# A decoder trunk on one core: V rows weighed singly, and a depthwise convolution with four taps of 32 channels on the partitions

## The diff under test

`weigh` is called in every slot for one V tile, not in every second slot for two. The four products of a slot go to one quarter of the array, where before the products of two tiles, on two quarters, alternated in pairs of halves.

The convolution keeps four shifted copies of the gated rows on the partitions (4 taps x 32 channels), so 8 runs of 4 taps cover the 31 taps. VectorE makes the 128x32 weights, 16 at a time, and TensorE makes 64 products of 128x32 by 128, on its four quarters in turn, in four portions (slots 32.2, 36.2, 40.2, 44.2); then the result is turned back. The gate product is written four times over by VectorE, 8 transposes take the place of 2, and block 0 takes the same way as the others. The 62 diagonals of ScalarE and the 62 products of a block are gone.

```diff
-CONV_STEPS = CC * TAPS
-TAP_SLOTS = -(-CONV_STEPS // TAP_STEP)
+CG = 8
+TAP_ROWS = 4
+TAP_RUNS = 8
+TAP_PARTS = 4
+TAPS_MADE = (30.6, 34.6, 38.6, 42.6)
+TAPS_SLOT = (32.2, 36.2, 40.2, 44.2)
...
-                if m:
-                    yield b + 29.2
-                    taken(act, ("wd", TB * l))
-                    diagonals(0, TAP_STEP)
...
+                yield b + 45.2
+                bank = full(act, ("ca", m))
+                for n in range(CC):
+                    e = f(conv_out[:, n, :], bank[:, n * P:(n + 1) * P], ACT.Identity, bias=cols[:, 9 + n:10 + n])
+                e.then_inc(out_of(("ca", m)), 1)
...
-                v.tensor_tensor(a_, a_, proj[:, O_CONV + CONV:O_CONV + 2 * CONV], ALU.mult).then_inc(s["glu_ready"], 1)
+                if l:
+                    full(dve, ("rb", m))
+                a_, b_ = [proj[:, lo:lo + CONV].rearrange("p (g c) -> p g c", g=CG) for lo in (O_CONV, O_CONV + CONV)]
+                for r in range(TAP_ROWS):
+                    e = v.tensor_tensor(glu[:, :, r * QUAD:(r + 1) * QUAD], a_, b_, ALU.mult)
+                e.then_inc(s["glu_ready"], 1)
...
             def convolution(m, b):
-                if m == 0:
-                    yield from first_convolution(b)
+                for part in range(TAP_PARTS):
+                    yield b + TAPS_MADE[part]
+                    if part == 0:
+                        taken(dve, ("wd", m // TB * TB))
+                    if part:
+                        dve.wait_ge(s["taps_used"], (TAP_PARTS - 1) * m + part)
+                    v.tensor_tensor(taps, over(channel_mask, TAP_RUNS // 2 * TAP_ROWS), each(wdT[:, part, :], QUAD),
+                                    ALU.mult).then_inc(s["taps_made"], 1)
...
-                bank = fill(("glu", m))
-                for n in range(CC):
-                    e = tr(bank[:, n * P:(n + 1) * P], proj[:, O_CONV + n * P:O_CONV + (n + 1) * P], ident)
-                filled(e, ("glu", m))
+                for n in range(2):
+                    bank = fill((f"glu{n}", m))
+                    for j in range(4):
+                        e = tr(bank[:, j * P:(j + 1) * P], glu[:, 4 * n + j, :], ident)
+                    filled(e, (f"glu{n}", m))
...
+                    pe.wait_ge(s["taps_made"], TAP_PARTS * m + part + 1)
+                    for j in range(TAP_RUNS // 2):
+                        run = part % 2 * (TAP_RUNS // 2) + j
+                        for q in range(4):
+                            e = mm(bank[q * QUAD:(q + 1) * QUAD, n * P:(n + 1) * P], taps[:, 4 * j + q, :],
+                                   hc[:, 4 * n + q, TAP_ROWS * run:TAP_ROWS * run + P],
+                                   start=run == 0, stop=run == TAP_RUNS - 1, tile_position=(0, q * QUAD))
...
-                    pe.wait_ge(s["diag_ready"], q + 1)
-                    mm(conv[:, n * P:(n + 1) * P], hc[:, n, k:k + P], cdiag[:, q % DIAGS, :],
-                       start=False, stop=False).then_inc(s["diag_used"], 1)
...
-                    if g >= 0 and p % 2:
-                        weigh(g, (p - 1, p))
+                    if g >= 0:
+                        weigh(g, (p,))
```

More of the change, by code:

```diff
@@ L60 @@
 C_PICKROW = C_COLUMN + PER_QUAD * QUAD
-C_END = C_PICKROW + 2
+C_CHANNEL = C_PICKROW + 2
+C_END = C_CHANNEL + QUAD
 Z_IDX, Z_COEF = 448, 448 + RUNS
@@ L201, in bank_uses @@
                 (5, 6, "xa"), (6, 7, "xb"), (8, 23, "p0 p1 p2"), (24, 24.5, "ra rb" if l else ""), (25, 26, "sq sk"),
-                (27, 28, "cn"), (28, 29, "glu" if t else "glu wd"), (30, 30.5, "q0 q1"), (31, 32, "kv0 kv1"),
-                (TAP_SLOT if m else 51.4, 53.3, "cv"), (36, 36.5, "hq0 hq1"), (37, 38, "hk0 hk1"), (39, 40, "s0 s1"),
+                (27, 28, "cn"), (28, 29.6, "glu0 glu1" if t else "glu0 glu1 wd"), (30, 30.5, "q0 q1"), (31, 32, "kv0 kv1"),
+                (TAPS_SLOT[0], 45.4, "ca"), (51.4, 53.3, "cv"), (36, 36.5, "hq0 hq1"), (37, 38, "hk0 hk1"), (39, 40, "s0 s1"),
                 (41, 42, "s2 s3" if t else "s2"), (43, 44, "s4 s5" if t else ""), (54.2, 54.9, "cr"), (55.6, 56.7, "pw"),
@@ L276, in build @@
         rows3 = sb("rows3", [P, AH * 2 * P])
-        hc = sb("hc", [P, CC, PAD + P])
+        hc = sb("hc", [P, CG, PAD + P])
         rowbuf = sb("rowbuf", [P, ADA_N])
-        cdiag = sb("cdiag", [P, DIAGS, P])
         modc = sb("modc", [P, LAYERS, COLS_B])
@@ L283, in build @@
         ccol = sb("ccol", [P, KC])
-        cols = sb("cols", [P, 9])
+        cols = sb("cols", [P, 11])
         sinkb = sb("sinkb", [P, SH])
@@ L287, in build @@
         wdraw = sb("wdraw", [P, CONV])
-        wdT = sb("wdT", [P, CC, 1 + TAPS])
+        wdT = sb("wdT", [P, TAP_PARTS, TAP_RUNS // 2 * TAP_ROWS])
         stat = sb("stat", [P, 18])
@@ L335, in build @@
         high_mask = cst[:, C_HIGH:C_HIGH + RUNS]
+        channel_mask = cst[:, C_CHANNEL:C_CHANNEL + QUAD]
         column_mask = cst[:, C_COLUMN:C_COLUMN + PER_QUAD * QUAD].rearrange("p (s m) -> p s m", s=PER_QUAD)
@@ L375, in build @@
         crow = view(win, 6528, CONV)
+        taps = view(win, 6528, TAP_RUNS // 2 * TAP_ROWS, QUAD)
+        conv_out = view(win, 6784, CC, P)
         hnT = view(win, 6784, CC, P)
@@ L384, in build @@
         rT = view(rows3, 2048, KC, P)
+        glu = view(rows3, 2048, CG, P)
         grow = view(rows3, 0, D)
         eq = view(junk, 0, TOPK // 2, NCAND)
-        first_conv = place[:, 1, :, :].rearrange("p a b -> p (a b)").rearrange("p (a b c) -> p a b c", a=2, b=CC)
         ring_all = ring[:, :, :].rearrange("p s n -> p (s n)")
@@ L454, in run_of @@
             return PER_QUAD * (k % (P // QUAD)) + k // (P // QUAD)
-        def conv_step(j):
-            return j // CC, j % CC
         XN_ORDER = [(1, 0), (1, 1), (2, 0), (1, 2), (2, 1), (1, 3), (2, 2), (2, 3)]
@@ L470, in build @@
         ln_in skr_in wpq_in0 wpq_in1 bank_full0 bank_full1 bank_full2 bank_out0 bank_out1 bank_out2 rms_sums rms_inverse rms_out
-        glu_ready rope_ready max_ready exp_out conv_made diag_ready diag_used conv_stats crow_out ln_stats xn_out h2T_out h_made
+        glu_ready rope_ready max_ready exp_out wdraw_clear taps_made taps_used conv_stats crow_out ln_stats xn_out h2T_out h_made
         q_half q_made q_out qT_made qT_out s_made s_out picks_ready gate_out idx_ready idx_spread idx_turned vidx_ready
@@ L501, in small_load @@
             eng.dma_start(wpw, w_pw[l].rearrange("(k p) n -> p k n", p=P)).then_inc(got, 16)
-            eng.dma_start(wdraw[0:1, :], b_dw[l:l + 1, :]).then_inc(got, 16)
-            eng.dma_start(wdraw[1:1 + TAPS, :], w_dw[l]).then_inc(got, 16)
+            eng.dma_start(wdraw[0:TAPS, :], w_dw[l]).then_inc(got, 16)
             eng.dma_start(cols[:, 0:2], g_q[l].rearrange("(k p) -> p k", p=P), allow_slow_non_contiguous=True).then_inc(got, 16)
             eng.dma_start(cols[:, 2:3], g_kv[l].rearrange("(k p) -> p k", p=P), allow_slow_non_contiguous=True).then_inc(got, 16)
-            for j, w in enumerate((g_conv, b_conv, b_pw)):
+            for j, w in enumerate((g_conv, b_conv, b_pw, b_dw)):
                 eng.dma_start(cols[:, 3 + 2 * j:5 + 2 * j], w[l].rearrange("(k p) -> p k", p=P),
@@ L704, in _ @@
             pool.wait_ge(s["x_in"], 16)
+            pool.wait_ge(s["wdraw_clear"], 1)
             small_load(pool, 0)
@@ L828, in mixing @@
                 if t:
[L829 to L832, removed]
                     chain(copy(hc[:, :, 0:PAD], hc[:, :, P:P + PAD]))
                     chain.sync()
-                bank = full(act, ("glu", m))
-                copy(hc[:, :, PAD:PAD + P], rows(bank[:, 0:2 * P], P, 2)).then_inc(out_of(("glu", m)), 1)
+                for n in range(2):
+                    bank = full(act, (f"glu{n}", m))
+                    for r in range(TAP_ROWS):
+                        cut4 = slice(r * QUAD, (r + 1) * QUAD)
+                        e = copy(hc[cut4, 4 * n:4 * n + 4, PAD - r:PAD - r + P],
+                                 bank[cut4, :].rearrange("p (a b) -> p a b", a=4))
+                    e.then_inc(out_of((f"glu{n}", m)), 1)
                 if t == 0:
                     bank = full(act, ("wd", m))
-                    copy(wdT[:, :, :], rows(bank[:, 0:2 * P], P, 2)[:, :, 0:1 + TAPS]).then_inc(out_of(("wd", m)), 1)
+                    for r in range(TAP_ROWS):
+                        cut4 = slice(r * QUAD, (r + 1) * QUAD)
+                        src = bank[cut4, 0:CG * QUAD].rearrange("p (n q t r) -> p n t q r", n=CC, q=4, t=TAP_RUNS)
+                        for n in range(CC):
+                            to = wdT[cut4, 2 * n:2 * n + 2, :].rearrange("p a (t q) -> p (a t) q", q=4)
+                            e = copy(to, src[:, n, :, :, r])
+                    e.then_inc(out_of(("wd", m)), 1)
                 yield b + 30.5
@@ L1125, in mixing @@
                     if m:
-                        dve.wait_ge(s["diag_used"], CONV_STEPS * (m - 1))
-                    chain(v.memset(hc[:, :, 0:PAD], 0.0))
+                        full(dve, ("ca", m - 1))
```

(49 more changed lines are left out.)

## What the kernel has to compute

```python
def conformer_conv(u, w_dw, b_dw, g_ln, b_ln, w_pw, b_pw):     # 256 channels, 31 taps
    a, gate = jnp.split(u, 2, axis=-1)
    h = a * jax.nn.sigmoid(gate)
    h = lax.conv_general_dilated(h, w_dw[:, None, :], window_strides=(1,),
                                 padding=[(CONV_WIDTH - 1, 0)],
                                 dimension_numbers=('NWC', 'WIO', 'NWC'),
                                 feature_group_count=CONV_CH) + b_dw
    h = jax.nn.silu(layer_norm(h, g_ln, b_ln))
    return h @ w_pw + b_pw

def peer(h, w_pq, sub_keys, u_tab, v_tab):
...
    def one_block(args):                                       # one block is 128 tokens
        xb, e, g = args
        a = jax.nn.gelu(jnp.einsum('bqd,bqkd->bqk', xb, u_tab[e]), approximate=False)
        return jnp.einsum('bqk,bqkd->bqd', g * a, v_tab[e])
```

## Where the time went without the edit

| | us |
|---|---|
| median of 3 runs | 1750.19 (1749.62 to 1752.22) |
| the profiled execution, its own time | 1757.36 |
| its span in the profile | 1755.6 |
| TensorE busy | 1208.0 (69%) |
| VectorE busy | 1032.1 (59%) |
| GpSimd busy | 980.3 (56%) |
| ScalarE busy | 390.2 (22%) |
| moved by DMA | 662.88 MB, mean 378 GB/s |

### One profiled run, no edit

How to read it: one execution, slowest core, us unless ns; L and a number is a source line. 1 busy time by engine, 2 the same in 40 slices (tenths; PEclk the granted TensorE clock), 3 DMA queues, 4 the chain that set the end, 5 groups by cost and what they waited for, 6 DMA issues and landing times.

```text
span 1755.6 us, 15371 instructions
## 1 busy us (share of the span) xinstructions
PE 1208.0 (69%) x4668; PEld 468.4 (27%) x4668; DVE 1032.1 (59%) x3054; ACT 390.2 (22%) x916; POOL 980.3 (56%) x1044
## 2 busy tenths in 40 slices
PE   6987468888656768887756657888665656565554
PEld 2444122542211222443211222344211111111111
DVE  0422846776656585666655665576656675766642
ACT  1323112451310032451310031442210021010000
POOL 2001456556666656556666656655566666766663
PEclk8998779999777889889878889899787777787777
DMA  9999999989999999999999989988999999999997
GB/s 371 404 368 353 405 409 406 398 305 390 398 404 409 406 388 404 408 346 384 392 407 409 406 335 406 380 283 332 370 390 389 385 345 391 409 350 382 365 353 269
DMA packets 189555, 662.88 MB, mean 378 GB/s; under 512 B 21474, under 2 KB 21827, under 8 KB 189474
## 3 DMA queue, kind: packets, MB, share of 16 engines
q0 software_dynamic: 148240, 538.63, 79.5%
q1 hardware_dynamic: 41234, 123.27, 18.2%
HBM read 660.78 MB, written 1.05 MB: 377 GB/s over the span
## 4 chain that ended last, share of the span: by engine, by line
PE 22%; DVE 21%; DMA 20%; issue 11%; POOL 10%; another core or an unknown queue 10%; ACT 4%; SPq 1%; DVEq 0%; POOLq 0%; ACTq 0%
DMA ring<-in_u_tab,uidx 11%; DVE ring L1323 9%; PE y L1797 8%; POOL ring L694 6%; DMA ring<-in_v_tab,vidx 5%; POOL ring L681 5%; PE qb L1737 3%; PE m L1490 2%; PE m L1688 2%; DMA wo<-in_w_ada 2%; DVE junk L1299 1%; DVE eidf L1301 1%; DVE junk L1297 1%; ACT rows L865 1%
## 5 line engine op out<-in xcount | busy, mean ns | idle before, releaser
L1797 PE MATMUL y<-ring,place 128*32 128x512 f32 x2048 | 623.7, 757 | 302.7 <-DMA ring<-in_v_tab,vidx 185.7
L1323 DVE SCALAR_TENSOR_TENSOR ring<-ring,hp 128x1024 f32<-128x1024 f32 x512 | 614.9, 1214 | 297.7 <-DMA ring<-in_u_tab,uidx 213.5
L681 POOL DMA_INDIRECT ring<-in_u_tab,uidx x512 | 486.2, 950 | 446.2 <-DVE ring L1323 178.5
L694 POOL DMA_INDIRECT ring<-in_v_tab,vidx x512 | 484.2, 946 | 285.6 <-issue 139.6
L1797 PEld LDWEIGHTS y<-ring,place 128*32 128x32 f32 x2048 | 122.8, 126 | 645.9 <-issue 641.9
L1737 PE MATMUL qb<-wpq,hT 128*128 128x512 f32 (+1 forms) x272 | 126.7, 610 | 11.8 <-DMA wpq<-in_w_pq 8.7
L1490 PE MATMUL m<-win,hT 128*128 128x480 f32 x186 | 88.1, 614 | 6.9 <-issue 3.2
L925 ACT ACTIVATE cdiag<-cst,wdT 128x128 f32<-128x128 f32 x186 | 61.7, 393 | 77.7 <-PE m L1688 40.5
L982 ACT ACTIVATE gexp<-best,nbest 128x16 f32<-128x16 f32 x32 | 9.9, 308 | 308.3 <-DVE nbest L1290 193.2
L1737 PEld LDWEIGHTS qb<-wpq,hT 128*128 128x128 f32 x272 | 52.5, 204 | 88.4 <-issue 81.5
L1632 PE MATMUL m<-wo,hT 128*128 128x512 f32 x112 | 58.0, 646 | 3.9 <-issue 3.8
(11 more groups left out here) (248 smaller groups left out, 1192.9 us busy)
## 6 DMA issues: line engine op xcount, KB each, us to landing
ring<-in_w_ada SPq DMA_DIRECT2D x35, 1024.0 KB, 12.1
wpq<-in_w_pq SPq DMA_DIRECT2D x28, 1024.0 KB
win<-in_w_in SPq DMA_DIRECT2D x31, 720.0 KB
wo<-in_w_o SPq DMA_DIRECT2D x20, 512.0 KB
ring<-in_u_tab,uidx POOLq DMA_INDIRECT x512
ring<-in_v_tab,vidx POOLq DMA_INDIRECT x512
win<-in_w_ada SPq DMA_DIRECT2D x7, 1024.0 KB, 20.7
wo<-in_w_ada SPq DMA_DIRECT2D x6, 1024.0 KB, 18.5
```

The lines of the kernel that those rows point to most:

```text
L681: nc.gpsimd.indirect_dma_start(out=ring[:, n % UR, :], out_offset=None, in_=u_flat, in_offset=bass.IndirectOffsetOnAxis(ap=uidx[:, g % 2, ...
L694: nc.gpsimd.indirect_dma_start(out=ring[:, slot, :], out_offset=None, in_=v_flat, in_offset=bass.IndirectOffsetOnAxis(ap=vidx[:, g % 3, ru ...
L1323: v.scalar_tensor_tensor(ring[:, n % UR, :], ring[:, n % UR, :], 1.0, HP[:, :], ALU.mult, ALU.mult, accum_out=dots[:, g % 2, k:k + 1]).the ...
L1797: e = mm(Y[n][lo:lo + QUAD, :], place[:, g % 2, run_of(k), :], ring[:, V_PLACES[g * TOPK + k][0], n * 512:(n + 1) * 512], start=g % PH == ...
```

## A guess before measuring

It took gathers to bound the plain stretches, and nearly as much TensorE beside the next block's mixing; about 40 us lost there, less 15 us gained in plain stretches, gave 1774 us, 1.4% slower, range 1728 to 1812 us.

## Timing with the edit

The kernel now needs 1.9% more time.

| | before | after |
|---|---|---|
| median, same chip, 10 runs each | 1753.22 us | 1784.51 us |
| lowest to highest | 1747.93 to 1761.23 | 1780.25 to 1793.02 |
| ratio after / before | | 1.0189, 95% interval 1.0163 to 1.0215 |
| span of the profiled execution | 1755.6 us | 1778.7 us |
| TensorE busy | 1208.0 us | 1366.8 us |

The change makes the kernel 1.9% slower, some 31 us between the medians. The ratios here are estimated from all runs of both kernels, each with its interval; the quotient of the two medians can differ a little (here it is 1.018).

The account below looks back on a forecast made before the run.

Parts of the forecast that it names:

- A tile alone takes the time of a pair: V products on TensorE: a lone tile, four records on one quarter, should take the same 1.84 us as two tiles together.
- This adds 0.92 us a tile, about 50 us of work in a 180 us stretch, and about 40 us to the kernel: Mixing stretches: some 58 tiles each, about 50 us more TensorE work; 12 to 15 us lost in each of three.
- the sum of 190 us of work in 180 us: TensorE in a mixing stretch: 147.59 us before, plus 50 for lone tiles, minus 8 for the convolution.
- In the plain stretches sooner freed places give 15 us back: Plain stretches: a pair's earlier tile is freed sooner, V gathers wait less, 376 GB/s leaves room; 15 us off in all.
- The new convolution gives back little: TensorE beside the mixing: full products go, quarter records, transposes and weights come; an estimated 6 to 10 us less a block.
- The sum: Whole kernel: about 40 us lost in three mixing stretches, 15 us gained in plain ones; predicted 1774 us, slower by 1.4%.
- The rival: Mixing stretches: held more by DMA than TensorE, longer products fill idle time; 1732 us; chance of a faster kernel 0.34.

## Review

### Why the prediction was right in its direction and off in its terms

The prediction said slower, 1774 us, in a range of 1728 to 1812 us; the change measured 1784.51 us, and 1.89% slower where 1.4% was said. The direction came for the reason that was given; that the size came so near is luck, as the terms below show.

**The main cause.** V tiles that are weighed in slots of their own get other products between them in TensorE's queue, and then only one quarter of the array works: a lone tile takes 1.83 us (four records of 128x32 by 512 columns), and two tiles next to one another take 1.85 us together. Beside the next block's mixing the chain of waits runs through TensorE's queue for long stretches, so this becomes time: with the singles alone the V products had 18.4% of the chain from 225 to 1600 us, and 9.6% before. With the singles alone, on the old convolution, the kernel was 24 us slower (ratio 1.0138, interval 1.0088 to 1.0189). With each tile waited for and weighed by itself but both in one slot, nothing between them, it was as fast as before (0.9996, 0.9963 to 1.0030). With singles only between the mixings it was as fast as before too (0.9992, 0.9965 to 1.0018). So neither the separate handling nor the plain stretches cost anything beyond the noise of some 5 us; by the difference, the separation beside the mixings does. What the other products pay for being parted is small beside it: four query products took 1.92 and 1.91 us in two pieces where they took 3.63 us in one.

That quarters run side by side is also what the Trainium skill says, "TensorEngine Tiling (Array Packing)", Key Properties: different tiles of the array can execute weight loads and products in parallel. The trace agrees: two tiles in 1.85 us, one in 1.83 us.

**"A tile alone takes the time of a pair": right.** It was read from pairs alone: eight records on quarters in 1.84 us where eight on the whole array took 3.63 us, and weight loads that came two at a time. After the change the loads of a lone tile came one at a time, 0.43 us apart, and four records took 1.83 us.

**"This adds 0.92 us a tile, about 50 us of work in a 180 us stretch, and about 40 us to the kernel": right mechanism, too large.** In 620 to 800 us the V products grew from 61.43 to 87.89 us with the singles alone, by 26 us and not by 50. The term took every tile as lone, but products of the input projection come only in every second slot, so many neighbours still stand side by side and run in 1.85 us for eight records: in that stretch 34 of some 54 tiles stood alone. The clock rose as well, from 0.89 to 0.94 of full speed. Nor did the stretch fill up as the sum of 190 us of work in 180 us had it: TensorE was busy 157.09 us of it with the singles alone and 147.28 with both changes; the queue made the chain longer while TensorE still had idle time. The whole loss from the singles was 24 us and not 40.

**"In the plain stretches sooner freed places give 15 us back": wrong.** With singles in these stretches alone the kernel came out between 6 us faster and 3 us slower (the interval on 1757 us), which leaves no room for 15. The step read 376 GB/s in a plain stretch as room that a sooner V place would fill. Nothing showed that the wait for V places set the pace there; TensorE took 23.5 us more work in 200 us of such a stretch, with both changes, and gathers went out as before, 137 against 136.

**"The new convolution gives back little": the sign was wrong.** The work was about right: with it TensorE is busy 9.8 us less in 620 to 800 us than with the singles alone, where 6 to 10 us less were said. But alone it made the kernel slower by some 7 us (ratio 1.0042, 1.0011 to 1.0072). The prediction weighed it only beside the retrieval and put the start at nothing. The first block's convolution also runs in the start, where before VectorE did it beside the rest; now ScalarE makes eight copies of 0.58 us and the copies of the tap table ahead of copies that TensorE waits for, and the products stand in TensorE's queue. The first V gather started 9.8 us late with both changes and 7.9 us with the convolution alone; runs whose start was that of before had it up to 2.6 us late. With two copies for eight the kernel was at 1.0011 (0.9985 to 1.0037), which points to the copies but does not settle their share: in the start of that run the clock was lower than before (0.61 against 1.00 in 68 to 74 us). How the rest is split between the transposes, the tap table and the products was not tried. So the cause of these 7 us is shown to be the convolution, and where in it stays open.

**The sum.** 40 - 15, taken as some 24 us, against 24 + 0 + 7 = 31 us measured. The total came near by luck: the loss beside the mixing was put too high by 16 us, and a gain that did not come and a loss that was not seen made up 22 us the other way.

**The rival**, that the longer products fall into idle time because DMA sets the pace beside the mixings too, would have brought 1732 us. It holds between the mixings, where 33 us more of them in 400 us cost nothing clear of noise, and fails beside them, where by the difference nearly all of the 24 us are lost.

### What to carry to other kernels

Here a product that used a quarter of TensorE cost as much as one on the whole array (four records 1.83 us, against 3.63 us for eight); its gain was only in what ran on the other quarters at the same moment. So keep such products next to one another in the queue, and when a loop is cut finer, look at what will stand between them there. Price added work of an engine stretch by stage: the same longer products were free between the mixings and, by the difference of two runs, cost some 24 us beside them. And compare a stretch with more than one trace: a kernel as fast as that of before moved 367 GB/s in a stretch where the trace of before moved 381. And before moving work to another engine, look at every place in which it runs: a block that runs once in the start, with nothing beside it to hide it, is priced by its own chain.

### What the runs showed of the hardware that was not expected

- The order of issue within a pair did not matter. With all records of the first tile ahead of the second's, eight records still took 1.92 us in a plain stretch, where a lone tile of four takes 1.90 in the same view, and their loads came two at a time: TensorE started a product on a free quarter while records of another quarter that were ahead of it in the queue had not begun.
- With lone tiles the granted clock was higher. The profiled execution had 0.833 before and 0.906 with the singles alone, 0.884 with singles only between the mixings; in the plain stretch of 1400 to 1600 us it went from 0.76 to 0.89 with both changes. The figure is a mean of stretches at 1.2 and 2.4 GHz; TensorE was busy 141.65 us there and not 118.15, and more of it was at the higher level. How much of the added busy time this gave back was not tried.
- A ScalarE copy of 32 partitions by 512 took 0.58 us and one of 128 partitions by 512 took 0.59 us: the number of partitions did not matter there.
- With all four quarters in turn, the gain was 3.4 times. The chain of waits with the new convolution alone has 8 records of 128x128 by 128 columns (transposes), and that of the start after the change has 32 records of 128x32 by 128 columns, the convolution's products:

```profile
706.09 0.87 PE m L1389 x8
...
75.53 1.01 PE m L1648 x32
```

That is 0.109 us a record on the whole array against 0.032 us on quarters.
